# Two plain pairs of chunks at the start of each feed-forward part, and four weight sums of a pair as GpSimd additions

**Trace summary.** One profiled execution on the slowest core, in us unless ns is written; L12 is line 12 of the kernel. 1 busy time (PEld: TensorE's weight loads), 2 busy tenths in 40 slices (PEclk: granted clock), 3 DMA queues, 4 the chain that ended last, 5 costly groups with the idle time before them and its releaser, 6 DMA issues.

```text
span 1238.9 us, 18583 instructions
## 1 busy us (share of the span) xinstructions
PE 1190.8 (96%) x7307; PEld 1067.7 (86%) x7307; DVE 940.2 (76%) x1221; ACT 624.1 (50%) x955; POOL 257.3 (21%) x208
## 2 busy tenths in 40 slices
PE   8699999999999999999999999999969999999996
PEld 7689999999989888878888888888969989898995
DVE  5778888888868767777764577555887898978786
ACT  3654545454536767567642225341365454545453
POOL 3232323232102200111010020001332233332301
PEclk9899999999999999999999999999989999999999
DMA  8866877777846414222273516213665778786841
GB/s 262 249 152 177 197 195 182 206 182 211 198 138 207 141 45 108 72 60 68 69 221 102 170 34 188 80 39 119 186 146 120 217 166 221 153 235 140 239 120 68
DMA packets 140646, 188.42 MB, mean 152 GB/s; under 512 B 6528, under 2 KB 106896, under 8 KB 139536
## 3 DMA queue, kind: packets, MB, share of 16 engines
q1 hardware_dynamic: 121104, 126.92, 32.9%
q0 software_dynamic: 19248, 60.30, 23.4%
q10 hardware_dynamic: 208, 0.01, 0.0%
HBM read 137.93 MB, written 7.34 MB: 117 GB/s over the span
## 4 chain that ended last, share of the span: by engine, by line
PE 80%; DVE 12%; issue 4%; ACT 3%; DMA 1%; SPq 0%; DVEq 0%; ACTq 0%
PE bank L1085 16%; PE bank L1004 11%; PE banks_scores L1085 11%; PE bank L1006 11%; PE bank L1005 11%; DVE ring_lo L2089 5%; PE bank L1011 5%; PE banks_scores L1011 3%; PE banks_scores L1004 2%; PE banks_scores L1005 2%; PE banks_scores L1006 2%; DVE x_sum L2179 2%; ACT ring_hi L1628 2%; DVE op_lo L2089 1%; PE bank L1355 1%
## 5 line engine op out<-in xcount | busy, mean ns | idle before, releaser
L2089 DVE TENSOR_TENSOR ring_lo<-raw,ring_hi 128x1024 fp32r<-128x1024 f32 x191 | 245.7, 1290 | 95.8 <-ACT ring_hi L1628 95.3
L1628 ACT ACTIVATE ring_hi<-raw 128x1024 fp32r<-128x1024 f32 x191 | 200.7, 1056 | 93.0 <-PE bank L1006 33.2
L1085 PE MATMUL bank<-xT_hi,ring_hi 128*128 128x256 f32 x480 | 137.3, 286 | 7.3 <-DVE hf L2170 5.0
L1085 PE MATMUL bank<-xT_hi,ring_lo 128*128 128x256 f32 x480 | 137.3, 286 | 0.0
L1085 PE MATMUL bank<-xT_lo,ring_hi 128*128 128x256 f32 x480 | 137.2, 286 | 0.0
L1004 PE MATMUL bank<-xT_hi,ring_hi 128*128 128x512 f32 (+1 forms) x360 | 136.6, 379 | 0.3 <-DVE gate L2746 0.3
L1006 PE MATMUL bank<-xT_hi,ring_lo 128*128 128x512 f32 (+1 forms) x360 | 134.5, 374 | 0.0
L1005 PE MATMUL bank<-xT_lo,ring_hi 128*128 128x512 f32 (+1 forms) x360 | 134.3, 373 | 0.0
L1085 PE MATMUL banks_scores<-x_s,ring_hi 128*128 128x256 f32 x640 | 117.4, 284 | 6.9 <-DVE ring_lo L2089 6.9
L1085 PEld LDWEIGHTS banks_scores<-x_s,ring_hi 128*128 128x128 f32 x640 | 100.6, 192 | 11.1 <-DVE ring_lo L2089 10.1
L1085 PEld LDWEIGHTS bank<-xT_hi,ring_hi 128*128 128x128 f32 x480 | 93.3, 194 | 9.4 <-issue 8.0
(11 more groups left out here) (421 smaller groups left out, 3164.4 us busy)
## 6 DMA issues: line engine op xcount, KB each, us to landing
raw<-in_ffn_w_gate SPq DMA_DIRECT2D x44, 512.0 KB, 4.0
raw<-in_ffn_w_up SPq DMA_DIRECT2D x44, 512.0 KB, 5.6
wd<-in_ffn_w_down SPq DMA_DIRECT2D x20, 1024.0 KB, 5.1
raw<-in_mix_w_in SPq DMA_DIRECT2D x34, 512.0 KB, 3.8
t<-in_ffn_w_down SPq DMA_DIRECT2D x20, 512.0 KB, 7.3
raw<-raw POOLq DMA_DIRECT2D x20, 512.0 KB, 4.7
raw<-gate_t POOLq DMA_DIRECT2D x20, 512.0 KB, 5.6
t<-wd POOLq DMA_DIRECT2D x10, 512.0 KB, 6.7
```

The lines of the kernel that those rows point to most:

```text
L1085: mm = pe.matmul(dst, a[:, k, cols], b[:, k, :], start=fresh, stop=True, skip_group_check=True)
L1628: nc.scalar.activation(dst, src, copy).then_inc(unit_hi, 1)
L2089: nc.vector.tensor_tensor(dst, src, hi.bitcast(F32), ALU.subtract).then_inc(done, 1)
```

**Starting point.**

- time, median of 3 runs: 1238.95 us (1238.31 to 1239.45)
- the profiled execution's own time: 1240.66 us
- its span in the profile: 1238.9 us
- mean granted TensorE clock: 0.988
- busy: PE, DVE, ACT, POOL: 1190.8, 940.2, 624.1, 257.3 us
- GpSimd additions of weight sums: 40, of 2.9 us (first) and 2.6 us (second)
- accumulating DMAs for the gate and up weights: 40, of 512 KB

**Reference program.**

```python
D_MODEL, SEQ, D_FF = 1024, 512, 2816

def swiglu(x, w_gate, w_up, w_down):
    return (jax.nn.silu(x @ w_gate) * (x @ w_up)) @ w_down

x = layer_norm(ALPHA * x + 0.5 * swiglu(x, ffn1_w_gate, ffn1_w_up, ffn1_w_down), ln1_g, ln1_b)
x = layer_norm(ALPHA * x + hybrid_mixer(x, ...), ln2_g, ln2_b)
x = layer_norm(ALPHA * x + memory_cross_attention(x, mem, ...), ln3_g, ln3_b)
x = layer_norm(ALPHA * x + 0.5 * swiglu(x, ffn2_w_gate, ffn2_w_up, ffn2_w_down), ln4_g, ln4_b)
```

**Modification.**

`PLAIN` becomes 8: two pairs of chunks are plain, and the first group is number 2 (`FIRST`). In the order, the down units 1 and 4, and 5 and 2, of a quad follow each other, and the last quad's unit 5 stands ahead of the four closing tiles. The sums of x and the scaling of x are spread over the plain units, in one order for both parts. All four weight sums of a group are additions on GpSimd.

```diff
-PLAIN = 4
+PLAIN = 8
+FIRST = PLAIN // 4
...
     order = [("P", 0, j) for j in range(PLAIN)]
-    order += G(1, 0, 1, 4, 3, 5) + D(0, 0) + G(1, 2, 6)
     for d in range(1, QUADS):
         a, b, done = 2 * d, 2 * d + 1, d - 1
-        order += G(a, 0, 1) + (D(done, 0) if d > 1 else [])
-        order += G(a, 4, 3) + D(done, 1) + G(a, 5) + D(done, 4) + G(a, 2, 6) + D(done, 3)
-        order += G(b, 0, 1, 4, 3) + D(done, 5) + G(b, 5) + D(done, 2) + G(b, 2, 6) + D(done, 6)
+        order += G(a, 0, 1) + D(done, 0) + G(a, 4, 3, 5) + D(done, 1, 4) + G(a, 2, 6) + D(done, 3)
+        order += G(b, 0, 1, 4, 3, 5) + D(done, 5, 2) + G(b, 2, 6) + D(done, 6)
     a, done = GROUPS, QUADS - 1
-    order += G(a, 0, 1) + D(done, 0) + G(a, 4, 3) + D(done, 1) + G(a, 5) + D(done, 4) + G(a, 2) + D(done, 3) + G(a, 6)
+    order += G(a, 0, 1) + D(done, 0) + G(a, 4, 3, 5) + D(done, 1, 4) + G(a, 2) + D(done, 3) + G(a, 6)
     order += D(done, 2, 5, 6)
...
-                pool.dma_start(b12, b22, accum_op=ALU.add).then_inc(gate_sum[2], 16)
+                nc.gpsimd.tensor_tensor(b12, b12, b22, ALU.add).then_inc(gate_sum[2], 1)
...
-                pool.dma_start(raw_at((f, g, "21")), gate_t2[:, :], accum_op=ALU.add).then_inc(gate_sum[3], 16)
+                nc.gpsimd.tensor_tensor(raw_at((f, g, "21")), raw_at((f, g, "21")), gate_t2[:, :], ALU.add)\
+                    .then_inc(gate_sum[3], 1)
...
                 first_units() if f == 0 else first_units_2()
+                for chunk in (2, 3):
+                    gate_up(chunk % 2, n0 + 2 * chunk, chunk)
                 for kind, g, q in SEQUENCE:
                     if kind == "G":
                         group_product(g, q)
                     elif kind == "D":
+                        down_quad_product(g, q)
                         if (g, q) == (QUADS - 1, 5):
                             for j in TILE_ORDER[:4]:
                                 end_tile(j)
-                        down_quad_product(g, q)
-                        if (g, q) == (QUADS - 1, 5):
-                            for j in TILE_ORDER[4:6]:
-                                end_tile(j)
-                for j in TILE_ORDER[6:]:
+                for j in TILE_ORDER[4:]:
                     end_tile(j)
...
                 split(n0 + 4)
-                x_first_sum()
                 split(n0 + 5)
-                x_second_sum()
                 hidden(0)
...
                 split(n0 + 6)
+                x_first_sum()
+                split(n0 + 7)
+                hidden(1)
+                x_second_sum()
+                split(n0 + 8)
                 x_low(4)
-                split(n0 + 7)
                 x_low(3)
-                if f == 0:
-                    x_fourth_sum()
-                hidden(1)
-                split(n0 + 8)
+                split(n0 + 9)
+                hidden(2)
+                x_fourth_sum()
+                split(n0 + 10)
+                x_low(2)
+                split(n0 + 11)
+                part_low(0, 0)
+                hidden(3)
+                split(n0 + 12)
                 x_third_sum()
```

More of the change, by code:

```diff
@@ L81, in ffn_sequence @@
     order = [("P", 0, j) for j in range(PLAIN)]
-    order += G(1, 0, 1, 4, 3, 5) + D(0, 0) + G(1, 2, 6)
     for d in range(1, QUADS):
         a, b, done = 2 * d, 2 * d + 1, d - 1
-        order += G(a, 0, 1) + (D(done, 0) if d > 1 else [])
-        order += G(a, 4, 3) + D(done, 1) + G(a, 5) + D(done, 4) + G(a, 2, 6) + D(done, 3)
-        order += G(b, 0, 1, 4, 3) + D(done, 5) + G(b, 5) + D(done, 2) + G(b, 2, 6) + D(done, 6)
+        order += G(a, 0, 1) + D(done, 0) + G(a, 4, 3, 5) + D(done, 1, 4) + G(a, 2, 6) + D(done, 3)
+        order += G(b, 0, 1, 4, 3, 5) + D(done, 5, 2) + G(b, 2, 6) + D(done, 6)
     a, done = GROUPS, QUADS - 1
-    order += G(a, 0, 1) + D(done, 0) + G(a, 4, 3) + D(done, 1) + G(a, 5) + D(done, 4) + G(a, 2) + D(done, 3) + G(a, 6)
+    order += G(a, 0, 1) + D(done, 0) + G(a, 4, 3, 5) + D(done, 1, 4) + G(a, 2) + D(done, 3) + G(a, 6)
     order += D(done, 2, 5, 6)
     return order + [("L", 0, r) for r in range(2)]
-X_SUMS = ({3: 3, 4: 5, 2: 7, 5: 10}, {3: 3, 4: 5, 5: 8, 2: 10})
-X_HIGHS = ({3: 1, 4: 2, 2: 3, 5: 4}, {3: 1, 4: 2, 5: 3, 2: 4})
-X_LOWS = ({4: 1, 3: 2, 2: 3, 5: 4}, {4: 1, 3: 2, 5: 3, 2: 4})
+X_SUMS = {3: 3, 4: 5, 2: 7, 5: 10}
+X_HIGHS = {3: 1, 4: 2, 2: 3, 5: 4}
+X_LOWS = {4: 1, 3: 2, 2: 3, 5: 4}
 SEQUENCE = ffn_sequence()
@@ L100 @@
 FFN_UNITS = len(SEQUENCE)
-TILE_ORDER = (0, 1, 2, 3, 5, 7, 4, 6)
+TILE_ORDER = (0, 1, 2, 3, 5, 4, 7, 6)
 U_FFN1 = 0
@@ L178, in raw_tables @@
         keys = [(ffn_unit(f, "P", 0, j), ffn_unit(f, "P", 0, j)) for j in range(PLAIN)]
-        keys += [((f, g, b), ffn_unit(f, "G", g, q)) for g in range(1, GROUPS + 1) for b, q in BLOCKS.items()]
+        keys += [((f, g, b), ffn_unit(f, "G", g, q)) for g in range(FIRST, GROUPS + 1) for b, q in BLOCKS.items()]
         keys += [(ffn_unit(f, "L", 0, r), ffn_unit(f, "L", 0, r)) for r in range(2)]
@@ L375, in program @@
         gate = place("gate", [P, 2, SEQ], F32, z_gate)
-        squares_1 = place("squares_1", [P, 2, D], BF16, z_gate)
+        squares_1 = place("squares_1", [P, 2, D], BF16, z_q)
         c_hi = place("c_hi", [P, SEQ], BF16, z_p + 4096)
@@ L549, in group_no @@
         def group_no(f, g):
-            return GROUPS * f + g - 1
+            return (GROUPS + 1 - FIRST) * f + g - FIRST
         def hidden_count(f, g):
@@ L687, in down_sum @@
                     sp.dma_start(first_of_sum[:, :, :], down[:, 4 * d + 2 * h:4 * d + 2 * h + 2, HALF:D]).then_inc(t_in[h], 16)
-                for m in range(2):
+                for m in range(PLAIN // 2):
                     n = n0 + 2 * m
@@ L699, in ffn_units @@
                 for name in BLOCKS:
-                    block(1, name)
+                    block(FIRST, name)
                 if f == 0:
@@ L709, in ffn_units @@
                 down_rows(1, 0)
-                for name in BLOCKS:
-                    block(2, name)
                 for d in range(1, QUADS):
@@ L791, in gate_sums @@
                 landed_block(f, g, "12")
-                if g > 1:
+                if g > FIRST:
                     pool.wait_ge(unit_lo, ffn_unit(f, "G", g - 1, 3) + 1)
@@ L839, in weight_sums @@
             def weight_sums(f):
-                gate_sums(f, 2)
-                gate_sum_21(f, 2)
                 for d in range(1, QUADS):
@@ L911, in _ @@
             load_mem()
-            gate_sums(0, 1)
+            gate_sums(0, FIRST)
             pool.wait_ge(xt_lo, T_X1)
@@ L915, in _ @@
                 pool.dma_start(memT_spill[e], half[:, :, :].rearrange("p k m -> p (k m)")).then_inc(memT_spilled, 16)
-            gate_sum_21(0, 1)
             down_sums_0(0)
+            gate_sum_21(0, FIRST)
             weight_sums(0)
@@ L980, in _ @@
             pool.wait_ge(om_full, KC)
-            gate_sums(1, 1)
-            gate_sum_21(1, 1)
+            gate_sums(1, FIRST)
             down_sums_0(1)
+            gate_sum_21(1, FIRST)
             weight_sums(1)
@@ L1042, in ffn, with gate_up @@
             def ffn(f, n0):
-                def gate_up(side, n):
+                def gate_up(side, n, chunk):
                     for m in range(2):
                         ready(n + m)
+                        if m == 0 and chunk >= 2:
+                            pe.wait_ge(h_full, hidden_count(f, 0) + chunk - 1)
                         project(n + m, bank(2 * side + m))
@@ L1052, in corners_free @@
                     if q == 0:
-                        pe.wait_ge(*((silu_done, hidden_count(f, g - 2) + 2) if g > 2 else (h_full, hidden_count(f, 0) + 1)))
+                        pe.wait_ge(*((silu_done, hidden_count(f, g - 2) + 2) if g > FIRST + 1 else (h_full, hidden_count(f, 1) + 1)))
                     elif q == 1:
-                        pe.wait_ge(*((corner, k - 2) if g > 1 else (h_full, hidden_count(f, 0) + 2)))
+                        pe.wait_ge(*((corner, k - 2) if g > FIRST else (h_full, hidden_count(f, 1) + 2)))
                     elif q == 4:
                         pe.wait_ge(snap, k + 1)
-                        pe.wait_ge(x_sum_lo, 4 * f + X_LOWS[f][q])
+                        pe.wait_ge(x_sum_lo, 4 * f + X_LOWS[q])
                     elif q == 3:
-                        if g > 1:
+                        if g > FIRST:
                             pe.wait_ge(corner, k)
-                        pe.wait_ge(x_sum_lo, 4 * f + X_LOWS[f][q])
+                        pe.wait_ge(x_sum_lo, 4 * f + X_LOWS[q])
                     elif q == 5:
                         pe.wait_ge(snap, k + 2)
-                        pe.wait_ge(x_sum_lo, 4 * f + X_LOWS[f][q])
+                        pe.wait_ge(x_sum_lo, 4 * f + X_LOWS[q])
                     elif q == 2:
                         pe.wait_ge(corner, k + 2)
-                        pe.wait_ge(x_sum_lo, 4 * f + X_LOWS[f][q])
+                        pe.wait_ge(x_sum_lo, 4 * f + X_LOWS[q])
                     elif q == 6:
```

(66 more changed lines are left out.)

**Outcome.** The edit saved 1.5% of the run time.

The changed kernel took 1219.12 us (median of four executions, 1218.28 to 1224.2) beside 1239.2 us for the kernel before: a ratio of 0.9846, 95% interval 0.9818 to 0.9874.

A forecast was written before the change was run, and what follows sets the result against it. TensorE was taken to bound the steady stretch, but not the start of each feed-forward part, where VectorE's sums of x hold the first group. Sum: 1239 - 21 - 4 + 9 = 1223 us, between 1204 and 1244.

The forecast's parts named there:

- Starts: At the start of each feed-forward part, plain units replace seven products: some 31 us lost, 25 given back, net -21 us.
- some waits remain: At the two starts VectorE stays nearly full, so only 25 of the 31 us lost were counted as regained.
- Closing: At each end, moving a down product ahead of the closing tiles hides perhaps 2 us: -4 us.
- Additions: Four more GpSimd additions per pair of chunk pairs, about 1.4 us of VectorE each, cost +9 us in all.
- not yet the bound on average; local stalls of about 1 us: In some nine stretches VectorE rises from 51 to about 57 us, nearly full; stalls about 1 us each, +9.
- The strongest way to slower: VectorE becomes the bound; TensorE waits 4 us a stretch, nine stretches take 36 us, giving 1250 us; chance slower 0.16.

**Why the forecast came out near, and where its terms were wrong.**

The forecast was 1223 us and the measured time 1219.12 us (1239.2 us before). The direction and two of the mechanisms were right, the plain pairs at the starts and VectorE's time lost to the additions. The terms were not: the gain at the starts and the cost of the additions were too small, the pairing of the down units was put at nothing, and the errors cancelled. That the sum came within 4 us is luck. The main cause of the gain is the second plain pair at each start: with that part of the change alone the kernel took 1212.02 us beside 1239.39, 27.4 us less than before. The main loss is the additions on GpSimd: with two of the four weight sums put back as DMAs the changed kernel took 1200.58 us, 18.5 us less.

- *Starts: 25 us of about 31 come back, 4 go to extra matmuls, net 21.* Right in kind, too small. Before, from 37 to 70 us TensorE ran 129 small matmuls in 33 us at a mean clock of 0.79 while VectorE formed the sums of x. With the plain pairs alone the same window is full, at clock 1.00, and 28.1 us are gained by the second part's second group. The extra matmuls cost 1.7 us a part (21.8 us for four plain units, 20.1 for seven products), not 2. The step that failed is "some waits remain": with the plain pairs alone 0.4 us of waits are left in the first start (from 37 us on) and 2.2 us in the second.
- *Closing: a down product ahead of the closing tiles gives 2 us at each end, 4 in all; the pairing of the down units was given nothing.* The closing was right at one end of two, and the pairing was missed. With the additions absent, pairing and closing order together took the kernel from 1212.02 to 1200.58 us, 11.4 us. Of that, 6.9 us lie in the long stretches (groups 2 to 10 took 240.58 us for 244.04, twice), where pairing ends three waits for a weight unit in each part, of about 0.9 us each. The first part's closing shortened by about 3 us (49.2 us from its group 10 to the mixer's first write of `fa`, for 52.0), and the final closing did not: 29.6 us before, 29.45 after. The rest lies around the starts. With the additions present, undoing the pairing alone costs 6.9 us as well, but the traces put that loss at the starts; the equal number is chance.
- *Additions: 1.4 us of VectorE's time each, which leaves it nearly full; local stalls of 1 us in nine stretches, 9 us in all.* The price of one was right: VectorE is busy 979.0 us with them and 929.9 with the sums as DMAs, at 1209 instructions each, so 49.1 us for 36 additions, 1.36 us each. The cost to the kernel was put at half of what it is: putting the two sums back as DMAs saves 18.5 us. The step that failed is "not yet the bound on average; local stalls of about 1 us". An average of 57 of 59 us says little where VectorE's work comes unevenly: a single split grew from 1.22 to 3.72 us, the addition to x behind it came late, TensorE waited 2.08 us, and matmuls after the wait ran at the lower clock level (0.43 us apart for 0.23). The forecast also put nothing on the starts, where VectorE is fullest; in the profiled executions the additions cost 4.2 us up to group 2 of the first part, and 3.8 us between group 10 of the first part and group 2 of the second.
- *The strongest way to slower: VectorE becomes the bound.* It did in part. That the running time of the additions is what costs was shown by cutting them to eight columns in their places: the kernel took 1200.56 us. That they cost it through VectorE's fullness, and not through late sums, was shown with whole additions but VectorE's split of the down units halved: the kernel took 1206.01 us, its long stretches back at 240.6 and 241.0 us. The DMAs, which take longer than the additions from issue to result (4.7 and 6.5 us for 3.1 and 2.6), point the same way.

Put in one after the other, the parts are -27.4 us (plain pairs), -11.4 (pairing and closing order) and +18.5 (additions), which make -20.3 us; the whole change measured -20.1. That the steps meet the whole is no check, since each was measured from the one before it, and another order of putting them in would share the sum out differently. Without the additions the change would have been worth 38.8 us (1200.58 beside 1239.39).

One point stays open. The additions cost 18.5 us here and 9.3 us when put alone into the kernel before (1248.64 us), with the same 1.36 us of VectorE each. The profiled executions show where the difference lies: between groups 2 and 10 the additions cost 1.3 us in both parts together in the kernel before, and 15.1 us in the changed kernel (in an execution some 5 us slower than its median). With the additions kept and the down units of the changed kernel set apart again, these groups took 489.6 us, 1.5 us more than with the plain pairs alone. So it is in the order with paired down units that the additions slow the long stretches. There TensorE waits four times, 7.6 us in all, for VectorE's addition of a down product to x, and behind three of them its clock falls (granted 0.50, 0.63 and 0.62 in stretches of 3 to 5 us there); with the down units set apart, or without the additions, these waits are gone. Why the order without pairs escapes them was not tested.

**What to carry to other kernels.**

When an engine is behind at the start of a stage, put work there that needs little of it: four plain units, two of gate and two of up, in place of seven products cost 1.7 us more of matmuls per part and gained about 14 us net. An operation moved to GpSimd is not free of VectorE: price it by how much VectorE's operations beside it lengthen, and compare with how evenly VectorE is loaded, not with its mean. When a bundle of changes gains, take each part out once; here one part of three was eating half of what the other two brought. And look at pairs of parts: the order that saved 6.9 us in the long stretches is the one in which the additions cost most there.

**What the runs showed of the hardware that was not expected.**

The hold per addition was the same in two kernels: 1.36 us of VectorE's busy time for an addition of 128 x 1024 floats on GpSimd, in the kernel before (54.3 us for 40) as in the changed one (49.1 for 36). It is no constant: with the down units unpaired VectorE was busy 986.0 us, 57.4 more than with the plain pairs alone (928.6), or 1.59 us for each of 36, though these two kernels differ in the order of the closing too. An accumulating DMA of the same bytes, issued by GpSimd, lengthened VectorE's busy time by nothing that can be seen (929.9 us with DMAs, 930.8 with additions of eight columns), though it takes 0.9 us on GpSimd to issue.

A split can be held for longer than its neighbour lasts after it. In the second start of the changed kernel a split took 4.81 us, from 912.93 us, beside an addition recorded from 913.40 for 3.25 us, with two DMA issues of GpSimd just ahead of it. By these records the split began first and was held all the same, and so in the first start (5.02 us from 61.72 us, beside an addition recorded from 62.39 for 3.25 us); records on GpSimd are rough, and no run here settles it.
